# Mixture of experts on one core: the second block of an expert becomes a 64-slot block that carries both halves of the split operand in one stationary tile

## The chip, the cores and the metric

The kernel runs on one core of one Trainium2 chip (trn2). The metric is the device time of one execution in microseconds; the median of three runs is used, and a profiled execution stands beside it. Lower is better.

## What is computed

One decoder layer over 2048 tokens of 1024 channels, in float32: RMSNorm, a combined projection, rotary differential attention beside sliding-window attention, an output projection with residual, RMSNorm, a hierarchical mixture of experts with residual, and a final RMSNorm. The part that the change touches is the mixture:

```
el_sel = expert logits of the token's top group (8 of 32 experts)
v2, i2 = top_k(el_sel, 2); gates = softmax(v2) * p_top     # two experts per token
h   = silu(x_e @ w_gate[e]) * (x_e @ w_up[e])              # 1024 -> 512
y_e = h @ w_down[e]                                        # 512 -> 1024
out[token] += gate * y_e                                   # for both experts of a token
```

4096 (token, expert) pairs are spread over 32 experts, whose weights are 6 MB each. The number of tokens of an expert is known only on the chip.

## The kernel before, in words

Every engine has its own instruction stream; they meet at semaphores, and an engine works its stream strictly in order.

*Lists.* While the output projection runs, `choose` and `place` (L1170 to L1240, VectorE) find each token's two experts and its rank in each, and `scatter` (L1379) writes (row, gate, final row) into `slots_scratch`, a list with `SLOT_BLOCKS` = 16 blocks of 128 slots per expert, filled beforehand with padding rows (numbers from SEQ on). `block_table` (L1242) counts the blocks of 128 that each expert needs, at least one, and leaves the running sums in `starts` and `ends`.

*Precision.* A product in full precision is three matmuls in a reduced float32 format: `split_product` (L57) issues hi × w_lo, lo × w_hi and hi × w_hi. So each weight piece exists as a high and a low copy: ScalarE makes the high one (`highs`, L1835), VectorE the low one (`low`, L1877). An expert has 12 pieces (4 of gate, 4 of up, 4 of down); SyncE loads them in pairs into `raw_pieces` (L1581, L1706), each pair as soon as the low copy of the pair before it in that place is made.

*Experts.* `over_experts` (L1664) walks the experts on each engine. All blocks of an expert but the last run with `replaced` false; in the last, the weights of the next expert replace those in use, piece by piece. One block `b` is, in order of each engine:

- TensorE (L1954): gate product into `g_ps` (24 matmuls of 512 columns), up product into `u_ps` in two halves (48 of 256 columns) with `turn_h(b, 0)` inside the second, `turn_x(b + 1)` for the next block (8 transposes), then it waits for `y_ready` of the block before and runs the down product into `y_ps` (24 of 512) with `turn_h(b, 1)` after its first piece.
- ScalarE (L1834): highs(0), `square(b)` of a finished block of rows (L1818), highs(1, 2), silu into `hid`, highs(3, 4, 5), `copy_hT(b, 0)`, highs(6), `copy_xT(b + 1)`, `copy_hT(b, 1)`, highs(7 to 10), then y scaled by the gates in `own`, highs(11).
- VectorE (L1906): lows(0, 1, 2), `normalize(b)` of the finished rows into `final`, `hidden` and `split_hT` for each half between further lows, `split_xT(b + 1)`, lows(6 to 11).
- GpSimd (L1768) issues all indirect DMAs and works them off one at a time: wait for `x_in` of b, `gather(b + 1)` of x rows, `add(b)` (accumulating store of the y of block b − 1 into `acc_scratch`), `scale(b)`, `store(b)` of `final` into the output, `move_on(b)`, which waits until the add has landed, then the copy of the next slots into `own`, and `fetch_whole(b)`, the fetch of the rows that are now complete, which square and normalize of the next block use.

A token is complete once the higher of its two experts has been added; other rows carry a row number from SEQ on and are skipped by the DMA's bounds check in store and fetch. `gather` and `add` have no such check before: they move padding rows too.

Of the kernel before, what the change touches and what calls it, by code (L numbers as in the profile page):

```python
# [523 lines left out]
def attention(nc, sem, qk_d, v_d, lambdas, sinks, ident, passed, masks_d, o_d, mix_d, acc_d, n2_d, slots_d, empty_d,  # L524
# [57 lines left out]
    with ExitStack() as ctx:  # L582
# [103 lines left out]
        with nc.Block() as block:  # L686
            @block.sync
            def _(sp):
# [18 lines left out]
                for m, (kind, h, i) in enumerate(ORDER):  # L707
# [16 lines left out]
                    if (h, i) == (1, 1):  # L724
                        for rows in (acc_d, n2_d):
                            sp.dma_start(rows[SEQ:SEQ + P, :].rearrange("p (a b) -> p a b", a=8),
                                         zero[:, :, :].to_broadcast([P, 8, D // 8])).then_inc(cleared, 16)
                        sp.dma_start(slots_d.rearrange("(a b) c -> a (b c)", a=16),
                                     empty_d.rearrange("(a b) c -> a (b c)", a=16)).then_inc(cleared, 16)
# [266 lines left out]
SLOT_BLOCKS = SEQ // P  # L996
# [3 lines left out]
def output_projection(nc, sem, x, o_d, mix_d, wo_hi, wo_lo, wo_raw, wo_split, subln_g, norm2_g, w_rg, b_rg, w_re, b_re,  # L1000
                      ident, power, tables_d, n2_d, acc_d, slots_d, starts, ends, w_d, wg, wu,
# [10 lines left out]
    with ExitStack() as ctx:  # L1012
# [52 lines left out]
        home = sb("home5", [P, TOPK])  # L1065
        place_to = sb("place5", [P, TOPK])
# [8 lines left out]
        end_row = sb("end_row", [1, E])  # L1075
# [48 lines left out]
        PLACE = 12  # L1124
        PLACED = TILES * PLACE

        with nc.Block() as block:
            @block.vector
            def _(dve):
# [77 lines left out]
                def place(t, s):  # L1207
# [7 lines left out]
                    dve.tensor_scalar(home[:, :], eidx_f[:, s, :], float(SLOT_BLOCKS), None, ALU.mult)\  # L1215
# [8 lines left out]
                    dve.tensor_scalar(rank_block[:, :], rank[:, :], 7, None, ALU.arith_shift_right).then_inc(place_step, 1)  # L1224
# [6 lines left out]
                    dve.scalar_tensor_tensor(out=dest[:, t, :], in0=rank_block[:, :], scalar=1.0 - P * LISTED,  # L1231
                                             in1=place_to[:, :], op0=ALU.mult, op1=ALU.add).then_inc(place_step, 1)
# [3 lines left out]
                    dve.wait_ge(place_step, base + 10)  # L1236
                    dve.reciprocal(pair[:, t, 0, 1:2], den[:, :]).then_inc(place_step, 1)
                    dve.wait_ge(place_step, base + 11)
# [3 lines left out]
                def block_table():  # L1242
                    dve.wait_ge(counted, TILES + 1)
                    dve.tensor_scalar(count_i[0:E, :], count_ps, float(P - 1), None, ALU.add).then_inc(place_step, 1)
                    dve.wait_ge(place_step, PLACED + 1)
                    dve.tensor_scalar(nb_i[0:E, :], count_i[0:E, :], 7, None, ALU.arith_shift_right)\
                        .then_inc(place_step, 1)
                    dve.wait_ge(place_step, PLACED + 2)
                    dve.tensor_scalar(nb[0:E, :], nb_i[0:E, :], 1.0, None, ALU.max).then_inc(place_step, 1)
# [3 lines left out]
                    dve.tensor_copy(starts[0:1, :], start_row[:, :]).then_inc(place_step, 1)  # L1253
                    dve.tensor_scalar(end_row[:, :], start_row[:, 1:], -1.0, None, ALU.add).then_inc(place_step, 1)
                    dve.wait_ge(place_step, PLACED + 6)
                    dve.tensor_copy(ends[0:1, :], end_row[:, :])

                low_swa(0, 0)
                dve.wait_ge(early_in, 16)
# [281 lines left out]


MAX_TOK = 1e30
BLOCKS = 64
FF = 512
KF = FF // P

# [588 lines left out]
```

## Time and profile before

| | us |
|---|---|
| median of 3 runs (lowest, highest) | 2107.91 (2102.77, 2109.08) |
| profiled execution, its own time | 2109.44 |
| its span, first to last instruction | 2107.5 |
| TensorE busy in the span | 1989.9 (94%) |
| VectorE, ScalarE, GpSimd busy | 1323.2, 1157.9, 833.3 |

The span is what the trace shows; the time of the execution is 1.9 us longer. Busy times overlap, so they don't add up to the span, and matmuls are pipelined: an instruction's duration is longer than the distance to the next one's start. Which engine decides must be read stretch by stretch. The experts run from about 1222 us to the end; projection and attention come before and are not touched, apart from the list building.

### The profile page before, as it was taken

What the parts mean: (1) busy time and instruction counts of PE and PEld (TensorE: products, weight loads), DVE (VectorE), ACT (ScalarE), POOL (GpSimd) and SP (SyncE); (2) the same over time, 40 slices, a digit from 0 to 9 for tenths busy, and PEclk for the clock granted to TensorE, in tenths of its full rate; (3) what the DMA queues carried; (4) which work ended last, traced back from release to release, by engine and by line L of the source; (5) the groups of instructions that cost most, each with busy time, mean ns of one, the idle gap of its engine ahead of it and who ended that gap; (6) DMA issues with size and microseconds to landing.
All of it is one profiled execution on the core that took longest, in us unless ns stands there. A gap on an engine that the chain in (4) does not pass through costs nothing. (4 is left out here: it accounts for less than half of the span.)

```text
span 2107.5 us, 39825 instructions
## 1 busy us (share of the span) xinstructions
PE 1989.9 (94%) x12627; PEld 1696.8 (81%) x12628; DVE 1323.2 (63%) x2411; ACT 1157.9 (55%) x2421; POOL 833.3 (40%) x1024
## 2 busy tenths in 40 slices
PE   7999999979999999989999688999999999999997
PEld 5888888857777787868778577888888888888886
DVE  5333333338888888845565568777776667795763
ACT  4211111128888889853333267666666657674662
POOL 2322222213656644431332344444444434443443
PEclk9999999989999999999999899999999999999999
DMA  7433333365363543224544579988889988997863
GB/s 224 148 117 120 118 120 121 112 182 151 106 171 99 132 107 91 69 70 161 183 137 150 199 269 367 327 283 299 301 287 313 327 266 295 345 373 241 303 209 87
DMA packets 230708, 420.62 MB, mean 200 GB/s; under 512 B 27290, under 2 KB 165146, under 8 KB 206529
## 3 DMA queue, kind: packets, MB, share of 16 engines
q1 hardware_dynamic: 201312, 351.34, 48.8%
q0 software_dynamic: 29296, 68.03, 12.7%
q8 instruction: 54, 0.88, 0.2%
q14 instruction: 46, 0.37, 0.1%
HBM read 344.35 MB, written 110.41 MB: 216 GB/s over the span
## 5 line engine op out<-in xcount | busy, mean ns | idle before, releaser
L742 ACT ACTIVATE prob<-score,nmax 128x512 f32<-128x512 f32 (+3 forms) x464 | 263.8, 578 | 25.8 <-DVE nmax L892 25.4
L60 PE MATMUL proj<-w_in_lo,n1T_hi 128*128 128x512 f32 (+1 forms) x640 | 243.9, 381 | 3.4 <-DVE w_in_lo L245 3.3
L62 PE MATMUL proj<-w_in_hi,n1T_hi 128*128 128x512 f32 (+1 forms) x640 | 238.8, 373 | 0.0
L892 DVE TENSOR_REDUCE nmax<-score 128x2 f32<-128x1024 f32 (+3 forms) x232 | 212.5, 920 | 41.8 <-PE score L940 40.3
L61 PE MATMUL proj<-w_in_hi,n1T_lo 128*128 128x512 f32 (+1 forms) x640 | 238.7, 373 | 0.0
L60 PE MATMUL u_ps<-wu_lo,xT_hi 128*128 128x256 f32 x752 | 216.9, 288 | 0.0
L61 PE MATMUL u_ps<-wu_hi,xT_lo 128*128 128x256 f32 x752 | 213.4, 284 | 0.0
L62 PE MATMUL u_ps<-wu_hi,xT_hi 128*128 128x256 f32 x752 | 213.4, 284 | 0.0
L1879 DVE TENSOR_TENSOR wg_lo<-raw_pieces,wg_hi 128x1024 fp32r<-128x1024 f32 x124 | 148.0, 1221 | 92.3 <-ACT wg_hi L1840 92.3
L807 POOL TENSOR_SCALAR prob<-prob,scale,lam 128x512 f32<-128x512 f32 (+3 forms) x168 | 136.8, 826 | 154.4 <-DVE scale L879 144.8
L264 DVE TENSOR_TENSOR cosx<-proj,rope_sb 128x512 f32<-128x512 f32 (+1 forms) x64 | 37.8, 591 | 213.3 <-PE proj L62 209.5
L60 PE MATMUL y_ps<-wd_lo,hT_hi 128*128 128x512 f32 x376 | 155.5, 414 | 0.0
L1879 DVE TENSOR_TENSOR wd_lo<-raw_pieces,wd_hi 128x1024 fp32r<-128x1024 f32 x128 | 148.0, 1219 | 10.7 <-ACT wd_hi L1863 10.7
L759 ACT COPY aT<-aT_ps 128x512 f32<-128x512 f32 (+3 forms) x232 | 122.2, 527 | 53.0 <-PE aT_ps L957 51.1
L957 PE MATMUL aT_ps<-ident,prob 128*128 128x128 f32 x792 | 131.0, 281 | 18.5 <-DVE prob L898 14.5
L62 PE MATMUL y_ps<-wd_hi,hT_hi 128*128 128x512 f32 x376 | 147.4, 392 | 0.0
L61 PE MATMUL y_ps<-wd_hi,hT_lo 128*128 128x512 f32 x376 | 147.0, 391 | 0.0
L60 PE MATMUL g_ps<-wg_lo,xT_hi 128*128 128x512 f32 x376 | 146.5, 390 | 0.1
L61 PE MATMUL g_ps<-wg_hi,xT_lo 128*128 128x512 f32 x376 | 146.4, 389 | 0.0
L62 PE MATMUL g_ps<-wg_hi,xT_hi 128*128 128x512 f32 x376 | 146.4, 389 | 0.0
L61 PEld LDWEIGHTS u_ps<-wu_hi,xT_lo 128*128 128x128 f32 x752 | 144.7, 192 | 1.8
L60 PEld LDWEIGHTS u_ps<-wu_lo,xT_hi 128*128 128x128 f32 x752 | 144.4, 192 | 1.8
(261 smaller groups left out, 5176.8 us busy)
## 6 DMA issues: line engine op xcount, KB each, us to landing
raw_pieces<-in_w_down SPq DMA_DIRECT2D x64, 1024.0 KB, 10.6
raw_pieces<-in_w_gate SPq DMA_DIRECT2D x62, 1024.0 KB, 8.2
raw_pieces<-in_w_up SPq DMA_DIRECT2D x62, 1024.0 KB, 7.7
qk_scratch<-qkT SPq DMA_DIRECT2D x94, 256.0 KB, 2.6
xT_sb<-in_xT SPq DMA_DIRECT2D x16, 512.0 KB, 5.0
h<-in_x SPq DMA_DIRECT2D x16, 512.0 KB, 6.5
acc_scratch<-h SPq DMA_DIRECT2D x16, 512.0 KB, 3.1
n_scratch<-n SPq DMA_DIRECT2D x16, 512.0 KB, 5.6
```

What stands on the lines that cost most here:

```text
L60: pe.matmul(out, hi, w_lo, start=first, stop=False)
L61: pe.matmul(out, lo, w_hi, start=False, stop=False)
L62: return pe.matmul(out, hi, w_hi, start=False, stop=last)
L264: dve.tensor_tensor(cosx[:, slot, 0:heads, :], src, cos.to_broadcast([P, heads, HD]), ALU.mult)
L742: act.activation(prob[:, n % RING, c, 0:w], score[:, n % BUFS, c, 0:w], ACT.Exp, bias=nmax[:, c, n:n + 1], accum_out=part[:, c, n:n + 1]). ...
L759: act.copy(aT[:, u % TURNED, 0:w], aT_ps[:, 0:w]).then_inc(aT_ready, 1)
L807: ins = pool.tensor_scalar(slot[:, 1, :], slot[:, 1, :], scale[:, 1, u:u + 1], lam[:, 5:6], ALU.mult, ALU.mult)
L892: dve.tensor_reduce(nmax[:, :, n:n + 1], score[:, n % BUFS, :, 0:w], AX.X, ALU.max, negate=True).then_inc(max_ready, 1)
L957: mm = pe.transpose(aT_ps[:, n * P:(n + 1) * P], prob[:, u % RING, c, b * P:(b + 1) * P], ident[:, :])
L1879: dve.tensor_tensor(piece(LO, k), raw_piece(raw, k), piece(HI, k), ALU.subtract)\
```

## The change

1. *Blocks.* An expert with n tokens gets one full block (ranks 0 to 127) and max(0, ceil(n/64) − 2) small blocks of 64 ranks, which run before the full one. The list has 31 blocks per expert, laid out block-major; `starts` holds running sums of small blocks, `ends` is gone.
2. *Small block.* The slots of a small block are loaded twice, into partitions 0 to 63 and 64 to 127, so the gather brings each row twice. `xT` holds high and low copies side by side, and the columns 64 to 191 of it are (high of the second copy, low of the first): one stationary tile with both. Two matmuls (× w_lo, × w_hi) give the high part's product in 64 output partitions and the low part's in the other 64. `fold` (two identities of 64 stacked) adds and transposes the two parts in one float32 matmul each. For y, ScalarE scales the one half into `y_part`, VectorE adds the other.
3. *Padding* rows are skipped by bounds checks in gather and add; x is cleared once at the start. In `own` of a small block the first 64 slots are overwritten with padding.
4. *Order.* GpSimd: store and fetch_whole stand before add in every block. ScalarE: the square stands behind silu. VectorE: normalize stands behind split_xT in full blocks; it stays on VectorE in small ones too.
5. `place` has one dependent operation more, and GpSimd reads two counts more per full block.

```diff
+HP = P // 2
+SLOT_BLOCKS = 1 + (SEQ - P) // HP
...
             def expert(e, replaced):
+                first = small_count(eng, e)
+                last = small_count(eng, e + 1)
                 with eng.If(first < last):
+                    with eng.Fori(first, last) as n:
+                        small_block(n + e, e, n, last - n)
+                full_block(last + e, e, replaced)
...
 (GpSimd)
+                def one_block(b, after):
                     pool.wait_ge(x_in, b * 16 + 16)
                     pool.sem_inc(passed, 1)
                     gather(b + 1, within(after))
+                    store(b, b * 2 + 4)
+                    fetch_whole(b)
                     add(b)
-                    scale(b)
-                    store(b)
-                    move_on(b)
-                    pool.tensor_copy(own...)
-                    fetch_whole(b)
+                    normal_root(b)
+                def small_block(b, e, n, left):
+                    one_block(b, (left - 1) * N_EXPERTS + e)
+                    aim_store(b)
+                    move_on(b)
+                    pool.tensor_copy(own[:, :], slots[:, within(left * N_EXPERTS + e), :]).then_inc(own_ready, 1)
+                    pool.wait_ge(own_ready, b * OWN_STEPS + (OWN_STEPS + 1))
+                    pool.tensor_copy(own[0:HP, 0:3:2], pads[0:HP, 0:3:2]).then_inc(own_ready, 1)
+                    pool.wait_ge(own_ready, (b + 2) * OWN_STEPS)
+                def full_block(b, e, replaced):
+                    smalls = small_count(pool, e + 2) - small_count(pool, e + 1)
+                    one_block(b, smalls * N_EXPERTS + (e + 1))
+                    aim_store(b)
+                    move_on(b)
+                    pool.tensor_copy(own[:, :], slots[:, within(e), :]).then_inc(own_ready, OWN_STEPS)
...
 (ScalarE)
+                def small_block(b, e, n, left):
+                    act.wait_ge(g_done, b + 1)
+                    act.copy(hid[:, :], g_ps[:, :]).then_inc(part_out, 1)
+                    act.wait_ge(y_ready, b + 1)
+                    act.wait_ge(u_done, b * 2 + 1)
+                    act.copy(u_part[:, 0:HALF], u_ps[:, 0, 0:HALF]).then_inc(part_out, 1)
+                    square(b)
+                    act.wait_ge(h_turned, b * 2 + 2)
+                    act.activation(act_g[:, :, :], fold_ps[:, 0:KF, :], ACT.Silu).then_inc(silu_ready, 1)
+                    act.wait_ge(u_done, b * 2 + 2)
+                    act.copy(u_part[:, HALF:], u_ps[:, 1, 0:HALF]).then_inc(part_out, 1)
+                    copy_xT(b + 1)
+                    act.wait_ge(y_done, b + 1)
+                    act.wait_ge(own_ready, (b + 2) * OWN_STEPS)
+                    act.activation(y_part[HP:P, :], y_ps[0:HP, :, :], ACT.Copy, scale=own[0:HP, 1:2]).then_inc(y_scaled, 1)
 (full_block)
-                    highs(0)
-                    square(b)
-                    highs(1, 2)
+                    highs(0, 1, 2)
                     act.activation(hid[:, :], g_ps[:, :], ACT.Silu).then_inc(silu_ready, 1)
+                    square(b)
                     highs(3, 4, 5)
                     copy_hT(b, 0)
...
 (VectorE)
+                def small_block(b, e, n, left):
+                    small_hidden(b, 0)        # act_g * up, its high copy, its low copy
+                    small_hidden(b, 1)
+                    split_xT(b + 1)
+                    normalize(b)
+                    dve.wait_ge(y_done, b + 1)
+                    dve.wait_ge(y_scaled, n + 1)
+                    dve.scalar_tensor_tensor(out=y[HP:P, :], in0=y_ps[HP:P, :, :], scalar=own[HP:P, 1:2],
+                                             in1=y_part[HP:P, :], op0=ALU.mult, op1=ALU.add).then_inc(y_ready, 1)
...
 (TensorE)
+                def packed_product(out, packed, w_hi, w_lo, first, last):
+                    pe.matmul(out, packed, w_lo, start=first, stop=False)
+                    return pe.matmul(out, packed, w_hi, start=False, stop=last)
+                def fold_parts(out, raw, ks):
+                    for i, k in enumerate(ks):
+                        mm = pe.matmul(out[:, i, :], raw[:, k * P:(k + 1) * P], fold[:, :], start=True, stop=True)
+                    return mm
```

TensorE's small block runs gate, up with the six folds of gate and of the first up half inside the second half, turn_x, the two folds of the second up half, and down, all as `packed_product`.

## Rows read from the trace of the kernel before

**Rows 1.** Busy time by stretch: us, busy and count of PE, PEld, DVE, ACT, POOL; clock, DMA, GB/s.
```profile
1222.00:2086.00 864.00, 849.26 (x5064) 753.89 (x5063) 612.03 (x653) 565.53 (x699) 381.00 (x469) 1.00 0.86 294
...
1237.00:1337.00 100.00, 94.28 (x542) 83.46 (x541) 87.72 (x91) 79.35 (x96) 46.72 (x48) 0.97 0.99 359
```
**Rows 2.** Chain of waits, turns of x and first down matmul: start us, us, what.
```profile
1236.09 0.87 PE xT_ps L1943 x8
...
1335.86 0.87 PE xT_ps L1943 x8
...
1516.84 0.87 PE xT_ps L1943 x8
...
1552.83 0.87 PE xT_ps L1943 x8
1553.70 0.24 PE y_ps L60
```
**Rows 3.** Chain of waits in a block of the first run of single blocks.
```profile
1244.73 12.32 DMA acc_scratch<-y,own
...
1258.71 8.50 DMA whole<-acc_scratch,whole_at
...
1271.71 1.28 DVE final L1897
```
**Rows 4.** Landings: adds issued 1525.47 and 1543.45, fetches 1258.71 and 1217.68; all adds, all fetches.
```profile
acc_scratch<-y,own POOLq DMA_INDIRECT x1, 12.1
...
acc_scratch<-y,own POOLq DMA_INDIRECT x1, 6.1
...
whole<-acc_scratch,whole_at POOLq DMA_INDIRECT x1, 8.5
...
whole<-acc_scratch,whole_at POOLq DMA_INDIRECT x1, 2.4
...
DMA to landing us min/median/max: 6.0/11.7/12.8
...
DMA to landing us min/median/max: 2.2/4.5/9.9
```
**Rows 5.** Groups of instructions, 1222 to 2086 us: count, busy us, mean ns, idle before.
```profile
L1831 ACT CAST hT_hi<-g_ps 128x256 fp32r<-128x256 f32 x47 | 17.5, 373 | 71.6 <-PE g_ps L1951 71.6
```
**Rows 6.** Timeline of TensorE, the router's products and parts of a block: start us, us.
```profile
1165.55 1.95 PE L1446 MATMUL small_ps<-w_router_sb,n2T 128*128 128x36 f32 x16
...
1529.78 0.28 PE L60 MATMUL u_ps<-wu_lo,xT_hi 128*128 128x256 f32 x1
...
1532.90 0.28 PE L62 MATMUL u_ps<-wu_hi,xT_hi 128*128 128x256 f32 x1
...
1541.26 0.39 PE L60 MATMUL g_ps<-wg_lo,xT_hi 128*128 128x512 f32 x1
...
1545.34 0.39 PE L60 MATMUL g_ps<-wg_lo,xT_hi 128*128 128x512 f32 x1
```
**Rows 7.** Timeline of GpSimd in a second block of a pair.
```profile
1538.20 0.19 POOL L1776 COPY own<-slots 128x3 int32 x1 [0.29 <-POOL whole_at L1764]
...
1541.16 0.98 POOL L1722 DMA_INDIRECT x<-n_scratch,fetch  x1 [0.81 <-issue]
1543.45 1.58 POOL L1729 DMA_INDIRECT acc_scratch<-y,own  x1 [1.31 <-issue]
```
**Rows 8.** Timeline of SyncE's queue.
```profile
1525.88 2.60 SPq L1582 DMA_DIRECT2D raw_pieces<-in_w_down  x2
```
**Rows 9.** Timeline of ScalarE.
```profile
1543.85 1.05 ACT L1821 ACTIVATE sq<-whole 128x1024 bf16<-128x1024 f32 x1
...
1556.56 2.95 ACT L1840 CAST wd_hi<-raw_pieces 128x1024 fp32r<-128x1024 f32 x3
```
**Rows 10.** Chain of waits, GpSimd's reads of two counts.
```profile
1485.05 0.29 POOLq L1667
...
1485.69 0.28 POOLq L1668
```
**Rows 11.** Timeline of GpSimd at the start of the experts.
```profile
1212.73 0.18 POOL L1718 COPY fetch<-slots 128x1 int32<-128x1 int32 x1 [5.22 <-DMA own<-in_empty]
```

More of the change, by code:

```diff
@@ L1252, in block_table @@
                     dve.wait_ge(place_step, PLACED + 4)
[L1253 to L1256, printed above, removed]
+                    dve.tensor_copy(starts[0:1, :], start_row[:, :])
                 low_swa(0, 0)
@@ L1543 @@
 MAX_TOK = 1e30
-BLOCKS = 64
+SMALL_BLOCKS = 64
 FF = 512
@@ L1582, in load_pair, with experts @@
     eng.dma_start(raw[:, 2 * j:2 * j + 2, :].rearrange("p a b -> p (a b)"), source_pair(w_d, e, j)).then_inc(raw_in[j], 16)
-def experts(nc, sem, n2_d, acc_d, slots_d, empty_d, final_g, power, out, w_gate, w_up, w_down, ident, passed, wg, wu, starts, ends, hi_ready,
+def experts(nc, sem, n2_d, acc_d, slots_d, empty_d, final_g, power, out, w_gate, w_up, w_down, ident, passed, wg, wu, starts, hi_ready,
             lo_ready, raw, raw_in):
@@ new lines, in _ @@
+                listed = slots_d.rearrange("(p b) c -> p (b c)", p=P)
+                slot = slots[:, :, :].rearrange("p b c -> p (b c)")
+                SMALL = slice(3 * N_EXPERTS, None)
+                pool.dma_start(slot[:, 0:3 * N_EXPERTS], listed[:, 0:3 * N_EXPERTS]).then_inc(slots_in, 16)
+                for half in range(2):
+                    pool.dma_start(slot[half * HP:(half + 1) * HP, SMALL], listed[HP:, SMALL]).then_inc(slots_in, 16)
+                for padding in (own, pads):
+                    pool.dma_start(padding[:, :], empty_d.rearrange("(p b) c -> p b c", p=P)[:, 0, :]).then_inc(own_free, 16)
@@ L1783, in _ @@
+                pool.memset(x[:, :], 0.0).then_inc(x_cleared, 1)
                 pool.memset(y[:, :], 0.0).then_inc(y_ready, 1)
+                pool.tensor_tensor(fold[:, :], ident[:, 0:HP], ident[:, HP:], ALU.add).then_inc(fold_ready, 1)
+                first_smalls = small_count(pool, 1)
                 pool.wait_ge(own_free, 32)
-                gather(0, 0)
+                pool.wait_ge(slots_in, 48)
+                pool.wait_ge(x_cleared, 1)
+                gather(0, within(first_smalls * N_EXPERTS))
@@ L1789, in _ @@
                 pool.tensor_copy(final_at[:, :], own[:, 2:3].bitcast(I32)).then_inc(at_ready, 1)
-                pool.wait_ge(at_ready, 4)
-                pool.indirect_dma_start(whole[:, :], None, acc_d, bass.IndirectOffsetOnAxis(ap=whole_at[:, :], axis=0),
-                                        bounds_check=SEQ - 1, oob_is_err=False).then_inc(whole_in, 16)
-                pool.indirect_dma_start(out, bass.IndirectOffsetOnAxis(ap=final_at[:, :], axis=0), final[:, :], None,
-                                        bounds_check=SEQ - 1, oob_is_err=False).then_inc(stored, 16)
-                pool.sem_inc(own_ready, 1)
-                over_experts(pool, one_block)
+                pool.sem_inc(own_ready, OWN_STEPS)
+                over_experts(pool, small_block, full_block)
                 blocks = block_count(pool)
+                store(blocks, blocks * 2 + 4)
+                fetch_whole(blocks)
                 pool.wait_ge(x_in, blocks * 16 + 16)
                 pool.wait_ge(x_turned, blocks + 2)
-                pool.wait_ge(own_ready, blocks + 1)
+                pool.wait_ge(own_ready, (blocks + 1) * OWN_STEPS)
                 pool.sem_inc(passed, 1)
@@ L1808, in _ @@
                 pool.tensor_tensor(last_stat[:, 2:3], last_stat[:, 1:2], power[:, 0:1], ALU.pow).then_inc(last_step, 1)
-                store(blocks)
+                store(blocks + 1, blocks * 2 + 5)
                 pool.wait_ge(last_step, 5)
```

177 lines of the change are left out of this document (123 added, 54 removed).

## The prediction

> **What bounds the kernel now.** I read first the busy shares by stretch. From 1222 to 2086 us, 41% of the span, the experts run: TensorE is busy for 849 of 864 us at a granted clock of 1.00, and the DMA engines for 0.86 of it [rows 1]. Then the chain of waits: where nothing disturbs it, one block takes 18.0 us from one turn of x to the next (1516.84, and two blocks on 1552.83), all of it TensorE [rows 2]. 47 blocks of 18.0 would be 846 us, so some 20 us are stalls. The chain shows the commonest: an accumulating store of 12.32 us, a fetch of finished rows of 8.50 us, then ScalarE's square with its casts and `hid` behind it, then `final` on VectorE, and only then TensorE [rows 3]. So TensorE bounds most blocks, but GpSimd's serial loop (add, landing, own, fetch, gather) is close behind it, and in the run of single blocks from 1237 to 1337 us the DMA engines stand at 0.99 [rows 1].
>
> Each add lands either 12.1 us after its issue, while weight loads of SyncE are in flight, or 6.1 us when none are [rows 4]. Latency goes with the weights in flight more than with rows: expert 0 completes no token (a token is complete at the higher of its two experts), yet its fetch of zero valid rows took 8.5 us; the first of all fetches, which names padding rows only, took 2.4.
>
> **Which blocks change.** Routing the given inputs through the reference gives 80 to 168 tokens per expert. 17 experts have at most 128 and keep one block; 15 have 129 to 168 and had two blocks of 128 (32 + 15 = 47, the count of a once-per-block cast [rows 5]). After the change each of the 15 has one small block (2 to 40 tokens, 271 in all), ahead of its full one. None needs two.
>
> **TensorE's part.** Matmuls of 512 columns start 0.227 us apart ((1545.34 − 1541.26)/18), those of 256 columns 0.120 us apart ((1532.90 − 1529.78)/26) [rows 6]. A small block issues two products where the full one issues three: 16 × 0.227 (gate) + 32 × 0.120 (up) + 16 × 0.227 (down) = 11.1 us. The turn of x stays, 0.87. The 4 transposes of hid go (0.4 us) and 8 products with `fold` come. These are true float32 products, whose nearest rows are the router's: 8 of them, recorded as 16, in 1.95 us, 0.24 each; the lower bound is a transpose, 0.87/8 = 0.11 [rows 2, 6]. I take 0.24, the same kind of operation: 1.95 us. Sum 13.9 us (12.8 with the lower bound) against 18.0. Alone this gives −4.1 × 15 = **−61.5 us**.
>
> **What it adds in the pair.** Zero is the first gate matmul of the small block; its model in the trace is the block that starts at 1541.26 [rows 6].
> - Add of the preceding full block's y: issued at 1543.45, so at 2.2 [rows 7]. Weights are in flight at the small block, which follows a block that replaces weights: in the block before the model's, also the first of its pair (from 1523.3), SyncE issued the last two loads in the 2.6 us from 1525.88 [rows 8], and the add took 12.1. It lands at 14.3.
> - whole_at and own copies: that add was issued at 1525.47 and landed at 1537.6, and own was copied at 1538.20 [rows 4, 7], 0.8 with the copy's length; the new copy of `pads` and its wait repeat that step, 0.5. Own is there at 15.6, but TensorE finished the small block at 13.9.
> - ScalarE's y_part (1.1) and VectorE's y (1.3, priced by `final`, same width [rows 3]) follow: 18.0. TensorE needs this y only 12.4 us into the next block. ScalarE's first three highs (2.95 [rows 9]) queue behind y_part and end 5.8 us into the full block, when the gate product ends too; VectorE's lows (0, 1, 2) queue behind y and end at 21.6, hidden at 22.0, 1.6 ahead of the turn of hid. Nothing is lost, and little slack left.
> - GpSimd is behind. Before, `store` waited inside the add's flight and the fetch of finished rows went out 0.9 us after own. Now gather, store, fetch_whole stand in this order after own, and `full_block` reads two more counts, 0.64 each (1485.05 to 1485.69 [rows 10]). An indirect DMA holds GpSimd for about 1.0 (0.98 at 1541.16) and needs 0.7 to 0.9 ahead: from own to gather, with one such DMA and one copy between, 2.96 went by [rows 7]. So from own at 15.6: two counts and branch 1.6, copy and gap 1.0, gather and gap 1.7, store and gap 1.8 to 2.2, and fetch_whole goes at about 22.1. Landing takes 2.4 to 8.5; the median of all is 4.5 [rows 4]. At 26.6, 12.7 us into the full block.
> - ScalarE's square(b) now stands between silu and highs(3, 4, 5) and waits for the fetch of its own block; before, it waited for one issued a block earlier. Behind it: square 1.05, three highs 2.95, copy_hT 0.37, the split of the same size 0.4, handovers 0.2: 5.0 [rows 5, 9]. The down product may start at 17.7, where it started at 12.4 (1553.70 − 1541.26 [rows 2, 6]). **Stall 5.3.**
>
> So the pair lasts 13.9 + 18.0 + 5.3 = 37.2, or by the chain itself 2.2 + 12.1 + 1.3 + 6.5 + 4.5 + 5.0 + 5.6 = 37.2, against 36.0. Each fold being dearer or cheaper changes nothing in it; only the add's landing and the fetch's do. With an add at 6.1 the stall is nil (31.9, the lower end); with 12.1 and a fetch of 8.5 the pair is 41.2 (the upper end). One feedback counts the other way: a stalled full block delays lows 3 to 11 and with them the weight requests, so that fewer are in flight when the next small block's add goes. I take 11.0 for the add, nearer to 12.1 because the median of all 47 adds is 11.7 [rows 4], and get 36.1: 15 × 0.1 = **+2 us** in place of −61.5.
>
> **Single blocks.** Loop of GpSimd in the contended state now: own to add 9.7 (four counts 2.5 and branch 0.5, copy and gap 1.2, gather 1.7, store 1.9, fetch 1.9), flight 12.1, copies 0.8: 22.6; skipped padding (271 of 2176 rows) takes at most 0.6 off. Before, in the first run of singles, five turns of x took 1335.86 − 1236.09, 20.0 each [rows 2]. Nine singles follow a single: between 0 and +2.6, I take +1, **+9**. The other eight follow a pair with own early; between 0 and +3, I take +0.6, **+5**. Eight small blocks follow a single, whose fetch takes up to the 8.5 of [rows 4]: issued at 3.5, it lands by 12, square, silu and the fold of the second half wait where TensorE arrives at 9: 0 to +4, I take +1, **+8**.
>
> **Start, end, padding.** The start gains three loads of slots (the list doubles from 512 to 992 entries a partition) where GpSimd waited 5.22 for the loads, a memset of x and `fold` ahead of the spin; gather(0) waits for them: 0 to +6, I take **+4** [rows 11]. In block 0 store and fetch stand behind gather(1), which waits for the turn of x: square late, **+3**. Gone are stalls by normalize ahead of hidden, which is now behind split_xT: 0 to −20, I take **−8**; skipping padding (1920 rows less in adds, 1649 less in gathers, 14.6 MB of the 67 MB of GpSimd's queue) **−3**, since single runs sit at the DMA's limit. The thirteenth step of `place` is one small VectorE operation per tile beside TensorE's projection: 0 (0.2 if the last tile shows it). The larger prefill of slots_scratch runs beside attention, where the page's slices give DMA shares of 0.3 to 0.6: 0.
>
> Sum: +2 + 9 + 5 + 8 + 4 + 3 − 8 − 3 = +20. The profiled run took 2109.4 (span 2107.5 and 1.9 around it), the median of the runs is 2107.9: **2129 us**.
>
> **A page against this.** The Trainium skill, DMA: Bandwidth & Descriptors, section "Anatomy of one DMA", fits one DMA of this path as 2.0 us plus its bytes by 436 GB/s. By that a small block's add (18 rows, 74 KB) would take an estimated 2.2 us and a full one 3.2, and the chain above would vanish: the lower end of the first rival below. The trace agrees only where no weights are in flight (2.4 us for a fetch of no rows) and differs beside them (8.5 for none, 12.1 for the add) [rows 4]. The same page, "Queues, rings and completion order", says that an engine alternates between queue rows packet by packet, which fits the second.
>
> **Rivals.**
> - *TensorE keeps its gain* (faster). If adds in small blocks land in 8 us, because by the time they go fewer weights are in flight, own is there at 11.5, fetch_whole goes at 18.0 and lands at 22.5, the down product waits 1.2: pair 33.1, −2.9 × 15 = −43; singles and smalls ±0, start +7, padding −3: 2070. For it: 6.1 without weights, DMA share down by 14.6 MB. Against: the median add is 11.7 [rows 4], and at most 15 of the 47, those issued in a pair's second block, went out without weights in flight. It decides below a flight of 9.8: there the pair is 34.8, −18 in all against the +18 of the other terms. With no stall at all: 2109 − 61 + 7 = 2055.
> - *GpSimd's loop everywhere* (much slower). Flight 12.1 in pairs (37.2: +18), fetch 6.5 (+30 more), nine singles +2.2 (+20), eight +2 (+16), eight smalls +2.5 (+20), start +7, and the −11 of the last part: +100, 2209. It needs no relief by the feedback.
> - *No change*: pairs at 35 (−15), the rest +18: +3, 2112, within the 0.3% (6.3 us) that a measurement of this kernel can about tell from no change.
> That the small path is not taken is excluded by the counts.
>
> **Chances.** Forecast (2116 to 2165) 0.48, faster rival 0.34, loop rival 0.12, no change 0.06. Faster 0.34, same 0.06, slower 0.60. Signs are mixed, so: the likeliest case alone spans 2116 to 2165; the range for 8 in 10 is 2057 to 2178.
>
> **What would show it.** Right: in two-block experts, ScalarE's square of the full block idle before it, released by the DMA of whole, 12 to 14 us into the block; the down product 3 to 6 us late; 16 gate and 32 up products in 13.9 us; no DVE final ahead of hid. Wrong: adds under 9 us in small blocks, fetch_whole issued before 6 us into the full block, or full blocks at 18.0 behind small ones. If folds cost 0.11, only the small block gets shorter, not the pair.

## The result, and the profile after

The changed kernel takes 2248.99 us (median of 4 runs, 2246.48 to 2252.17), the kernel before 2108.49 beside it: ratio 1.067, interval 1.065 to 1.070. The forecast was 2129, its range ended at 2178. The direction was right and the size was not: +141 us in place of +21. The profiled run took 2250.33 with a span of 2248.4.

The page's first line and the experts' stretch (columns as in [rows 1]):

```profile
PE 1993.4 (89%) x12327; PEld 1679.0 (75%) x12328; DVE 1344.8 (60%) x2470; ACT 1163.8 (52%) x2436; POOL 871.9 (39%) x1044
```

```profile
1227.00:2222.00 995.00, 854.79 (x4771) 739.34 (x4771) 629.88 (x697) 571.34 (x715) 410.38 (x484) 0.92 0.72 239
```

Against [rows 1] TensorE is now idle for 140 us of the stretch (15 before), at a clock of 0.92 (1.00), and the DMA share fell from 0.86 to 0.72: no engine is at its limit on average, so the time is in waits. (An average only: in stretches like 1709 to 1719 us, below, the DMA engines are full.) What TensorE waited for (us, times, longest), and the group of ScalarE's square:

```profile
PE y_ps L60 <- DVE hT L1950: 96.1, 25, 9.5
PE g_ps L2043 <- ACT y_part L1888: 41.1, 12, 7.8
```

```profile
L1864 ACT ACTIVATE sq<-whole 128x1024 bf16<-128x1024 f32 x48 | 50.7, 1057 | 202.3 <-DMA whole<-acc_scratch,whole_at 202.3
```

Nearly all of TensorE's idle time (137 of 140 us) stands ahead of a down product, where hT is late (25 full blocks, 96 us), or ahead of the last folds of a small block, where ScalarE's copy of the up product is late (12, 41 us). Both copies stand behind ScalarE's square in its queue, and the square stood 202 us for the fetch of finished rows (45.5 us before). A stalled block, by the chain of waits:

```profile
1685.06 12.46 DMA acc_scratch<-y,own
...
1702.70 1.26 POOL fetch L1729
...
1706.45 1.64 issue
1708.52 11.09 DMA whole<-acc_scratch,whole_at
1720.78 0.93 ACT wg_hi L1901
1721.71 1.89 ACT wu_hi L1901 x2
1723.91 0.43 DVE hT L1950
...
1733.36 1.13 ACT y L1916
...
1735.71 12.23 DMA acc_scratch<-y,own
```

and GpSimd from one copy of own to the next in the same block:

```profile
1699.23 0.19 POOL L1812 COPY own<-slots 128x3 int32 x1 [0.26 <-POOL whole_at L1779]
1702.68 1.28 POOL L1729 COPY fetch<-slots 128x1 int32 x1 [3.26 <-issue]
1704.82 1.19 POOL L1733 DMA_INDIRECT x<-n_scratch,fetch  x1 [0.87 <-POOL fetch L1729]
1706.32 1.90 POOL L1770 DMA_INDIRECT out<-final,final_at  x1 [0.30 <-issue]
1708.52 1.96 POOL L1749 DMA_INDIRECT whole<-acc_scratch,whole_at  x1 [0.30 <-issue]
1710.78 2.54 POOL L1741 DMA_INDIRECT acc_scratch<-y,own  x1 [0.31 <-issue]
...
1722.65 0.37 POOL L1779 COPY whole_at<-own 128x1 int32<-128x1 int32 x1 [0.79 <-DMA acc_scratch<-y,own]
1723.28 0.19 POOL L1812 COPY own<-slots 128x3 int32 x1 [0.26 <-POOL whole_at L1779]
```

From one add to the next but one (1685.06 to 1735.71) two blocks go by in 50.7 us, 25.3 each, where the first run of single blocks before took 20.0 [rows 2]. This two-block ring is: 14.2 us from the add to own, 9.3 from own to the fetch (counts 3.3, fetch list 1.3, gather, store, gaps), 11.1 of the fetch's flight, 4.3 until VectorE makes hT, then 9 for a down product that takes 5.9 at full clock, then y and the next add. GpSimd's own loop, from own at 1699.23 to own at 1723.28, takes 24.1 us: the add goes 11.5 after own, where it went 5.3 after it in [rows 7], and lands 11.6 later. The clock in that block (TensorE alone: us, busy, clock, DMA share, GB/s):

```profile
1709.00:1715.00 6.00, 6.00 (x52) 1.00 1.00 382
1715.00:1719.00 4.00, 0.10 (x1) 1.00 1.04 352
1719.00:1724.00 5.00, 0.00 (x0) 0.60 0.43 89
1724.00:1727.00 3.00, 2.43 (x6) 0.50 0.95 309
1727.00:1730.00 3.00, 3.00 (x10) 0.50 0.75 224
```

After some 9 us of waiting TensorE runs at its lower level, 1.2 GHz, for the first half of the down product. Landings of the changed kernel (median us, all blocks; [rows 4] had 11.7 for adds and 4.5 for fetches):

```profile
x<-n_scratch,fetch POOLq DMA_INDIRECT x48, 5.1
whole<-acc_scratch,whole_at POOLq DMA_INDIRECT x48, 7.4
acc_scratch<-y,own POOLq DMA_INDIRECT x47, 11.3
```

An unstalled small block, TensorE's first gate product, folds, turn of x, first down product and the next block's first:

```profile
1774.32 0.39 PE L2038 MATMUL g_ps<-wg_lo,xT 128*128 128x512 f32 x1
...
1780.93 1.00 PE L2043 MATMUL fold_ps<-fold,hid 128*128 128x64 f32 x8
...
1783.22 1.04 PE L2025 MATMUL xT_ps<-ident,x 128*128 128x128 f32 x8
...
1784.53 0.50 PE L2038 MATMUL y_ps<-wd_lo,hT 128*128 128x512 f32 x1
...
1788.37 0.40 PE L60 MATMUL g_ps<-wg_lo,xT 128*128 128x512 f32 x1
```

14.05 us, the 13.9 of the forecast. The table gives all runs, with mean block lengths in us (from a block's first gate product to the next block's). A pair is the two blocks of one expert, S the first of them and F the second; a single is the only block of its expert. The ratio is given by its 95% interval:

| kernel | median us | ratio to before | S | F | single |
|---|---|---|---|---|---|
| before | 2108.5 | | 18.2 | 18.0 | 19.1 |
| changed | 2249.0 | 1.065 to 1.070 | 18.3 | 22.9 | 22.7 |
| e1 fetch early | 2204.6 | 1.044 to 1.050 | 20.7 | 18.3 | 21.7 |
| e2 square late | 2248.2 | 1.064 to 1.073 | 22.4 | 18.3 | 22.6 |
| e3 both | 2248.1 | 1.065 to 1.071 | 22.1 | 18.3 | 23.0 |
| e4 old blocks, new order | 2221.0 | 1.053 to 1.061 | 20.5 | 18.1 | 23.2 |
| e5 small blocks, old order | 2114.4 | 1.004 to 1.009 | 14.7 | 21.5 | 19.3 |
| e6 e1 + add ahead of store | 2251.7 | 1.069 to 1.073 | 21.4 | 18.5 | 23.8 |
| e7 add first, fetch late | 2498.9 | 1.186 to 1.192 | 23.7 | 25.4 | 30.2 |
| e9 e6 + add ahead of gather | 2343.2 | 1.114 to 1.119 | 23.3 | 19.0 | 26.4 |
| e10 before, gather in flight | 2158.8 | 1.023 to 1.028 | 19.9 | 18.2 | 20.6 |
| e11 e5, gather in flight | 2171.9 | 1.031 to 1.037 | 16.1 | 19.8 | 22.7 |
| e12 store moves nothing | 2247.7 | 1.064 to 1.072 | 17.8 | 23.4 | 22.2 |
| e13 light weights | 2093.6 | 0.990 to 0.996 | 14.0 | 21.5 | 18.4 |
| e15 before, both places late | 2274.1 | 1.079 to 1.085 | 23.5 | 18.0 | 23.4 |
| e16 before, middle final | 2124.9 | 1.007 to 1.012 | 19.0 | 18.1 | 19.3 |
| e17 old GpSimd order | 2285.8 | 1.083 to 1.088 | 22.3 | 20.2 | 23.5 |
| e18 e17, middle final | 2122.3 | 1.005 to 1.011 | 17.5 | 18.6 | 19.6 |
| e19 e1, middle final | 2173.9 | 1.028 to 1.034 | 17.0 | 20.1 | 22.5 |
| e20 TensorE kept busy | 2262.1 | 1.072 to 1.077 | 18.2 | 23.7 | 22.5 |

The medians are of 4 to 6 runs, of 2 in e12 and 3 in e13. The kernel before, run again beside each group, had medians of 2101.7 to 2108.5, so the text takes differences to before within a group, and differences between rows of two groups are good to some 7 us.

### The profile page after: what moved, and what is told of

Its sections match the earlier page's. It is cut to its first block and busy times, and to the rows that moved or that the text cites. A ratio compares the mean times of both kernels' runs of the same rounds, so it can differ in the third digit from the quotient of the medians.

```text
span 2248.4 us, 39887 instructions
## 1 busy us (share of the span) xinstructions
PE 1993.4 (89%) x12327; PEld 1679.0 (75%) x12328; DVE 1344.8 (60%) x2470; ACT 1163.8 (52%) x2436; POOL 871.9 (39%) x1044
## 5 line engine op out<-in xcount | busy, mean ns | idle before, releaser
L60 PE MATMUL y_ps<-wd_lo,hT 128*128 128x512 f32 x256 | 121.7, 475 | 96.2 <-DVE hT L1950 96.1
L1864 ACT ACTIVATE sq<-whole 128x1024 bf16<-128x1024 f32 x48 | 50.7, 1057 | 202.3 <-DMA whole<-acc_scratch,whole_at 202.3
L60 PE MATMUL u_ps<-wu_lo,xT 128*128 128x256 f32 x512 | 147.2, 287 | 0.0
L1939 DVE TENSOR_TENSOR wu_lo<-raw_pieces,wu_hi 128x1024 fp32r<-128x1024 f32 x124 | 145.9, 1218 | 0.0
L61 PE MATMUL u_ps<-wu_hi,xT 128*128 128x256 f32 x512 | 144.3, 282 | 0.0
L62 PE MATMUL u_ps<-wu_hi,xT 128*128 128x256 f32 x512 | 144.1, 281 | 0.0
L60 PEld LDWEIGHTS y_ps<-wd_lo,hT 128*128 128x128 f32 x256 | 56.3, 220 | 113.0 <-issue 102.4
L60 PEld LDWEIGHTS proj<-w_in_lo,n1T_hi 128*128 128x128 f32 x640 | 121.1, 189 | 25.5 <-issue 3.6
L975 PE MATMUL o_ps<-v_sb,aT 128*128 128x128 f32 x1088 | 137.4, 277 | 1.6 <-ACT o_swa L774 1.5
L62 PEld LDWEIGHTS proj<-w_in_hi,n1T_hi 128*128 128x128 f32 x640 | 121.0, 189 | 23.1
L61 PEld LDWEIGHTS proj<-w_in_hi,n1T_lo 128*128 128x128 f32 x640 | 121.2, 189 | 20.6
```

The lines of the kernel that those rows point to most:

```text
L60: pe.matmul(out, hi, w_lo, start=first, stop=False)
L61: pe.matmul(out, lo, w_hi, start=False, stop=False)
L62: return pe.matmul(out, hi, w_hi, start=False, stop=last)
L975: mm = pe.matmul(o_ps[:, i % 2 * DV:(i % 2 + 1) * DV], aT[:, u % TURNED, b * P:(b + 1) * P], v[:, h % 2, j // P + b, :], start=(u == FIRST ...
L1864: act.activation(sq[:, :], whole[:, :], ACT.Square, scale=1.0 / math.sqrt(D), accum_out=ss[:, :]).then_inc(ss_ready, 1)
L1939: dve.tensor_tensor(piece(LO, k), raw_piece(raw, k), piece(HI, k), ALU.subtract)\
```

## The experiments

### First: fetch, square, or the blocks themselves (e1 to e4)

```
e1  one_block: gather, store, add, root (no fetch_whole here)
    after the copy of own: + fetch_whole(b + 1);  before the loop: + fetch_whole(0)
e2  full: square(b) behind copy_hT(b, 1);  small: square(b) behind copy_xT(b + 1)
e3  both
e4  before.py:  one_block: gather, store of b - 1, fetch_whole(b), add, scale, aim, move_on, own
    ScalarE: square(b) behind silu;  VectorE: normalize(b) behind split_xT
```

> The changed kernel, with the fetch of finished rows (fetch_whole) issued at the end of the block before, right behind the copy of own, instead of behind gather and store of the block that squares it. Nothing else is moved. Theory A (order): in the changed kernel TensorE stalled 148 us ahead of down products and lost some 50 us more to the lower clock behind those stalls, because ScalarE's square waits for a fetch of its own block. The fetch now goes about 9 us earlier, square finds its rows there, and most of this goes: 2080 to 2140 us. Theory B (GpSimd's loop): the loop of own copy, gather, store, add and the add's flight of 11 to 12 us bounds the blocks whatever the place of the fetch: 2200 to 2250. Theory C (the small blocks themselves are dear, by folds, halves and copies): no change, 2240 to 2255.

> The changed kernel, with ScalarE's square moved back: in a full block behind copy_hT of both halves, in a small block behind copy_xT. The fetch stays where the change put it. Theory A: hid and its casts no longer wait for the fetch, so the stall ahead of the down product goes; what stays is that VectorE's final, and with it the next block's store, fetch and add, come as late as before or later. 2110 to 2190 us, and the square's idle time no longer stands in front of a down product. Theory B: 2200 to 2250. Theory C: 2240 to 2255.

> The changed kernel with both moves: fetch at the end of the block before, square behind the casts of hid. Theory A: both ends of the wait are apart by most of a block, down products are not held up; TensorE at its own pace would give 2048, and the start (5 us later) and what GpSimd's loop leaves in pairs come on top: 2060 to 2130 us. Theory B: 2200 to 2250, as its add still lands 12 us after the issue. Theory C: 2240 or more.

> The kernel before, with 47 blocks of 128 slots, but with the change's order of the steps that every block has: GpSimd issues gather, the store of the block before, the fetch of finished rows, then the add; ScalarE squares behind silu; VectorE makes final behind split_xT. No small blocks, no skipped padding. Theory A: the order alone costs most of what was lost; every other contended block stalls by 5 to 10 us ahead of its down product: 2170 to 2260 us. Theory B (the loop is only too long for the shorter small blocks; a full block of 18 us hides it): 2105 to 2130. Theory C: 2105 to 2115.

The order alone, on the old blocks, costs 117 us (e4), so most of the loss has nothing to do with small blocks; "the blocks are dear" is out as the main cause. But theory A as I wrote it held in e4 alone: the early fetch gives back only some 40 us (e1, in theory B's range), square late alone gives nothing (e2), and together with the early fetch it takes those 40 us away again (e3). Theory B, GpSimd's loop alone, is out by e4: full blocks do not hide it. What took the place of the old wait in e1 (all engines' waits, us, times, longest):

```profile
POOL final_at L1764 <- DMA out<-final,final_at: 149.9, 36, 7.7
POOL whole_at L1779 <- DMA acc_scratch<-y,own: 144.9, 46, 5.2
...
PE xT_ps L2026 <- DMA x<-n_scratch,fetch: 107.7, 31, 6.6
POOL whole L1749 <- DVE final L1958: 102.9, 25, 7.6
```

TensorE waits for x instead of hT, since GpSimd issues the gather behind own, and from one copy of own to the next it takes 22.4 us in one block of that trace (1313.69 to 1336.06: own to add 8.8, flight 11.9) and 24.5 on average in singles. And the fetch itself waits for final. The wait had two owners, and taking one away showed the other.

### Where the loop can be cut (e5 to e9)

```
e5  changed blocks, list and padding; GpSimd: gather, add, root, store, move_on, own, fetch_whole
    ScalarE: square ahead of silu (small: first);  VectorE: normalize ahead of hidden
e6  e1, and add(b) ahead of store
e7  changed kernel: gather, add, store, fetch_whole
e9  e6, and add(b) ahead of the counts and of gather
```

> The changed kernel's small blocks, doubled list and skipped padding, but the steps of a block in the order of the kernel before: GpSimd issues gather, add, then store inside the add's flight, then own, then the fetch; ScalarE squares at the start of a block, VectorE makes final ahead of hid. Theory A (GpSimd's loop from own to own sets the pace, and the change made it longer by putting store and fetch ahead of the add): the loop is 20 us where weights are in flight, as before, and 14 where not. Two blocks of an expert need 34 in place of 32 of TensorE and 36 before: 2104 + 5 (start) - 15 x 2 = about 2080, range 2060 to 2115. Theory B (small blocks are dear in themselves, +28 us on top of the order as the run of the old blocks in the new order suggests): 2120 to 2140.

> The changed kernel with the fetch of finished rows at the end of the block before, and the add directly behind gather, ahead of the store. Theory A: the early fetch alone left a loop of 22.4 us (own to add 8.8, flight 12.1, copies 1.4). Without the store's 2.3 us it is 20.1, which is the loop before: singles 20 us in place of 22, pairs shorter by 2 to 4: 2204 - 17 x 2 - 15 x 3 = about 2125, range 2090 to 2150. Rival (order of the adds is nothing, the flight of 12 us alone): 2190 to 2205.

> The changed kernel with the add directly behind gather, ahead of the store and of the fetch; the fetch stays in the block that squares its rows. Theory A: the loop of own to own is 20.1 us in place of 24.3, but the fetch goes 2.3 us later after gather, so square, hT and the down product wait longer in every stalled block; the chain of fetch, square, hT, final, store is now the longer one: 2200 to 2240. If only the loop counted, it would be 2125 like the run with both; if only the square's wait counted, 2260 or more.

> As the run with the early fetch and the add directly behind gather, but with the add as the first DMA of the block, ahead of the two extra counts and of the gather of x. Theory A: loop 18 us or less where y is ready (the gather's 1.7 us and the counts leave it), but the gather goes behind y, so x may come up to 2 us late for its turn. Between 2070 and 2120, under the run with the add behind gather by 0 to 40 us. Rival (the gather of x is as critical as the add): equal or slower by up to 30 us.

e5 is 13 us slower than before, at the upper end of theory A's range (2060 to 2115): the small blocks in the old order are no gain and hardly a loss. TensorE saves its 3.5 us in S (14.7) and loses them in F (21.5), which waits for hid, and hid for final, 44.5 us in all (14.7 us before). e6, e7 and e9 missed the ranges of theory A by 100 to 260 us, all on the same point (e7 is covered only by its open-ended "2260 or more"). In e6 GpSimd:

```profile
1304.24 2.56 POOL L1741 DMA_INDIRECT acc_scratch<-y,own  x1 [0.30 <-issue]
1307.11 1.02 POOL L1770 DMA_INDIRECT out<-final,final_at  x1 [0.30 <-issue]
...
1319.38 1.18 POOL L1764 COPY final_at<-whole_at 128x1 int32<-128x1 int32 x1 [9.89 <-DMA out<-final,final_at]
```

The add lands at 1316.7, and the store issued 2.9 us behind it at 1319.2, 12.1 us after its issue. In the new order own waits for this block's own store, so whatever is put ahead of the store is paid again; in the old order own waits for the store of a block earlier. In e9 a gather issued 4.3 us behind the add lands after 12.0 us, 3.8 us behind the add; in e7 the fetch behind add and store takes up to 12.6. Moving the add forward does not shorten a loop in which others stand behind it.

### Is it bytes, order in the queue, or the weights (e10 to e13)

```
e10 before.py: store(b), then gather(b + 1) inside the add's flight, then move_on, own, fetch_whole
    (own's rows copied to a small tile one block earlier)
e11 the same on e5
e12 changed kernel: store's index tile is pads[:, 2:3], so no row is written
e13 changed kernel: SyncE loads [:, 0:256] of each pair's 2048 columns from expert 2 on
```

> The kernel before, with one thing moved on GpSimd: the gather of the next x is issued inside the flight of the add (behind the store) and no longer behind own and the fetch of finished rows; the rows of own are copied to a small tile first, so that the copy of own and the fetch follow the gather. Theory D (the pace of a contended block is the chain own, issue, add, flight, own): the gather's 2.9 us leave the chain, singles at 20.0 come down to 18.0 to 18.5, most of the 22 us of stalls go: 2080 to 2093 us. Theory E (GpSimd's DMA queue is served in order and its four transfers of a block need about 20 us beside weight loads, whenever they are issued): no change, 2098 to 2108.

> The small blocks of the changed kernel with the old order of the steps (the run of 2114 us), and the gather of the next x inside the flight of the add. Theory D: the chain of a block is 17 us beside weights, and a pair needs no more than TensorE's 32: 2114 less 15 x 3 to 4 and less 17 x 1: 2040 to 2075, faster than both kernels. Theory E: the queue still has its transfers to serve, 2100 to 2115.

> The changed kernel, its store of finished rows aimed at padding rows in every block, so that the instruction, its wait and its place stay, and it moves no rows (the finished rows are left unwritten, except those of the last block's own store). Theory E (transfers of one queue follow each other): the add behind it lands 3 to 4 us sooner and the fetch 2 to 3: 2150 to 2200 us. Theory D (only issue and flight count): the issue stays, 2235 to 2250.

> The changed kernel, but SyncE loads only an eighth of each pair of weight pieces from expert 2 on (256 of 2048 columns; the rest of the piece keeps the values of an earlier expert). Instructions, waits and order are the same. If the weight loads beside GpSimd's transfers make the flights long: adds land in 6 us in place of 11.3, fetches in 2 to 3 in place of 7.4; the loop is then 11.5 + 6 + 1 = 18.5 us, no single stalls by more than 1, and the whole takes 2080 to 2140 us. If the flights are long for another reason (serial issue, the rows themselves): 2200 to 2250.

Both theories of e10 and e11 fell: they are 54 and 58 us slower than what they start from. The gather now waits for the turn of x, 82 us in e10, and own and the fetch behind it go later. e12 changes nothing, as theory D said: a store that moves no rows leaves the fetch at 7.7 us and the add at 11.4 (7.4 and 11.3 above), so neither waits for the store's bytes; the store itself lands in 2.9 us (median) in place of 3.8. e13, which falls into the range announced for it, shows what makes most of the flights' length:

```profile
whole<-acc_scratch,whole_at POOLq DMA_INDIRECT x48, 3.9
...
acc_scratch<-y,own POOLq DMA_INDIRECT x47, 7.3
```

With an eighth of the weight bytes in flight and the same instructions, adds land in 7.3 us and fetches in 3.9, S runs at 14.0 and singles at 18.4, and some 150 us go. Only F stays long, 21.5, with TensorE waiting 31 us in all for hT: the serial part alone (S's add, own, and gather and store ahead of the fetch) is enough to hold up the square there. So the order of the steps and the weight loads beside them act together: the old order hides the long flights, the new one does not.

### Which part of the order (e15 to e19)

```
e15 before.py: square(b) behind silu, normalize(b) behind split_xT; GpSimd as before
e16 before.py: square(b) behind silu, normalize(b) behind split_hT(b, 0)
e17 changed kernel, GpSimd as in e5, square and normalize as changed
e18 e17, normalize(b) behind split_hT(b, 0) (small: behind the first half)
e19 e1, normalize(b) placed as in e18
```

> The kernel before, with only ScalarE's square moved behind silu and VectorE's final behind split_xT, as in the change; GpSimd keeps its order (add, store, own, fetch). Theory A (GpSimd's new order carries the loss, by putting the fetch 8 us later): square no longer stands in front of silu, final no longer in front of hid; own may come 1 to 2 us later, since it stands behind the store, which waits for final: 2090 to 2125 us. Theory F (the place of square and final carries the loss, since hT and the next x wait behind them): 2150 to 2220.

> As the run before it, but with final behind split_hT of the first half, and not behind split_xT. Theory A: the store and own come 3 us sooner than there, hid does not wait: equal to the kernel before or up to 15 us faster, 2088 to 2108. Theory F: 2130 to 2200.

> The changed kernel with only GpSimd's order put back (gather, add, root, store, own, fetch); square stays behind silu and final behind split_xT. Theory A: the loss of the order goes nearly whole, 2100 to 2135, near the 2114 of the small blocks in the old order. Theory F: 2180 to 2250.

> As the run before it, with final behind the first half of hT in full and small blocks. Theory A: stalls of hid on final, 4.5 us in a block where weights are in flight, are gone and own is no later: 2075 to 2110, at or under the kernel before. Theory F: 2150 to 2230.

> The changed kernel with the fetch at the end of the block before (the run of 2205 us), and VectorE's final moved from behind split_xT to behind the first half of hT. In the run without this, GpSimd's fetch waited 103 us for final, and the fetch, gather, store and add are issued in that order. If the place of final carries what is left of the order's loss, the fetch goes up to 4 us sooner in every second block: 2140 to 2180 us. If the chain of own, fetch, gather, store, add (22.4 us where weights are in flight) carries it, no more than 10 us go: 2195 to 2210.

Theory A of e15 and e17, that GpSimd's order alone carries the loss, is refuted: put back alone it makes things worse (2286 against 2249), since store, and own behind it, then wait for a final that comes late. Theory F named the place but not the size: e15 and e17 lie 54 and 36 us above its ranges, e16 and e18 between those of the two theories. GpSimd in e15:

```profile
1306.40 1.15 POOL L1755 DMA_INDIRECT out<-final,final_at  x1 [10.71 <-DVE final L1896]
...
1308.17 0.75 POOL L1776 COPY own<-slots 128x3 int32 x1 [0.39 <-POOL whole_at L1764]
```

Its add had landed at 1303.5, so own is 4 us late here; over all blocks the store waited 427 us for final, 132 before. With final five instructions earlier on VectorE the same kernels take 2125 and 2122: the place of one VectorE instruction of 1.28 us is worth 149 and 163 us. And e19 takes some 31 us off e1 by the same move, within the range given for the place of final. So I read the place of final and GpSimd's order as a pair: final behind split_xT forces the store into the next block, and the store there forces fetch and add back. No version that loads all its weights beats the kernel before; e5 comes nearest.

### Is the low clock on the path (e20)

```
small:  turn_x(b + 1);  + spin(pe, g_ps[:, 128:256], ident, 20)
full:   turn_x(b + 1);  + with pe.If(first < last): spin(pe, fold_ps[:, 0:2, :], ident, 26)
```

> The changed kernel, in which TensorE fills its waits in the experts with two blocks: 20 transposes of the identity behind the turn of x in a small block (about 2.2 us), 26 behind the turn of x in the full block that follows (about 2.9 us); where it would have waited anyway these cost nothing. In the changed kernel 22 of those 29 blocks stall, and their down products then take 1.4 to 2.8 us longer than 5.7 (3.5 in the small ones) at a granted clock of 0.5. If that lower clock is on the path, their down products come down to 5.7 and 3.5, 15 to 30 us go and the fillers of unstalled blocks cost 10 to 15: 2225 to 2245 us. If the clock is only a symptom (GpSimd's loop sets the pace): 2249 to 2265, with shorter down products and longer stalls.

It takes 13 us more, a number in the range of "only a symptom", but the run does not separate the two. Down products get shorter, from 4.6 to 3.9 us in S and from 7.1 to 6.3 in F, and they start later, by 0.6 in S and by 1.8 in F, which is more than F gains. Part of the delay is the fillers themselves: where no block waits, S goes from 14.0 to 16.1 us and F from 18.3 to 21.1, some 22 us in nine blocks, of which all but 13 came back elsewhere. So how much of the low clock (some 50 us summed over the down products of the changed kernel) is on the path stays open, in pairs as in singles; the stalled chain above has one slow down product in its ring.

## Why the prediction was wrong

In short: the prediction followed the wait through the fetch of finished rows in the full block of a pair alone. Single blocks and small blocks got a bounded allowance from GpSimd's loop of 22.6 us instead, taken at +1 or less; measured, that loop takes 25.0 us in singles, the small blocks stall too, and both together make nearly all of the 120 us that the forecast missed. By its own terms, each against the same blocks:

- **Small block 13.9 (TensorE −61.5).** Right: 14.05 unstalled. Six folds take 1.26 us, 0.21 each, against 0.24.
- **The pair's chain, 37.2.** The mechanism and its parts in F were right: own to fetch 7.1 us (6.5), flight 4.7 (4.5), square 10.9 to 13.1 us into the block in nine of the 14 F measured (12.7), S's add 11.5 (12.1). The announced sign, square idle behind silu and no final ahead of hid, is there, though 12 to 14 us into the block in four only. That F lasted 22.6 on average, the last one included (23.3), is in part luck: behind five of the six small blocks of at most 15.8 us F lasted 24.4 to 26.3, with down products of 7.2 to 8.4 us at the low clock in place of 5.7, and behind a late small block it was shorter, since own then came earlier in F. For the same reason a sign announced for "wrong", the fetch issued before 6 us into F, is met in ten of 15.
- **"One feedback counts the other way … I take 11.0".** Hardly any relief came: adds in small blocks took 11.5 on average (11.7 before), 0.5 above the 11.0 taken, 8 us over the pairs. A small miss.
- **"Eight small blocks follow a single … I take +1", and none of the rest stalls.** Failed. Small blocks behind a single lasted 20.0, those behind a pair 16.3: over 13.9 that is 6.1 and 2.4. ScalarE's square stands there ahead of silu and of the second half, and waits for a fetch that is issued 8.4 us after own and takes 8.8 (means of the 15). The pair's sum had S at TensorE's own time, with no stall. With the rest of the pair, pairs cost +4.6 each, +69, where pair and smalls stood at +10.
- **"Nine singles follow a single, +1"; eight behind a pair, +0.6.** This step failed. They lasted 25.2 (nine) and 20.0 (seven; block 0 is the eighth), against 19.9 and 18.2 before: +48 and +13, where +14 in all stood in the sum; it missed by 47 us, the pairs with their small blocks by 59. The difference of the loop, 22.6, to 20.0 was treated as an upper bound to be shaded down; it was too low even as a value. The loop itself was mis-sized: own to add takes 11.5 us in the rows above and 12.0 on average in singles, where 9.7 stood, and own to own 24.1 and 25.0, where 22.6 stood. That the mean of all singles is 22.7 is a coincidence of 25.2 and 20.0. And the chain through the fetch (9.8 us from own to fetch, 8.8 of flight, square, hT, down product, y, add), which the prediction walked for F alone, is as long as the loop or longer: 25.3 us a block in the case above.
- **Fetch 4.5, "the median of all".** The median mixes blocks with and without weights in flight. In singles and small blocks it was 8.8, as [rows 3] (8.5) had shown; only in F was it 4.7.
- **Start +4.** 5.4 (first gate product at 1229.8 against 1224.4), the wait for the list and pads. **Block 0's late square +3:** block 0 took 18.4, so nothing.
- **End: no term.** The store and fetch of the last final stand ahead of the last gather of x, which goes at 2229.89, 3 us after the last down product, where it went 5 us ahead of it before. The end grew by 5.4 (21.0 against 15.6 from the last block's end).
- **Gone stalls −8.** The waits for hid ahead of turn_h went, 14.7 us, and showed up as worse ones. **Padding −3:** e5's singles, with padding skipped, are no shorter than before (19.3 and 19.1); not tried alone.
- **TensorE's clock: no term.** 0.92 in the experts (1.00 before). It makes the down products of F 1.4 us and those of singles 0.8 us longer on average; how much of that is on the path is open (e20).

Sum: +48 +13 +69 +5.4 +5.4 = 141, the measured difference. The rival "GpSimd's loop everywhere" (2209, chance 0.12) named the mechanism, a loop that no feedback relieves, and was itself 40 short: it gave singles +2.2 with the same loop of 22.6 and had no term for the end. It got little weight because the medians of adds and fetches seemed to leave room for relief.

The Trainium skill's DMA: Bandwidth & Descriptors, "Anatomy of one DMA", does not cover this state: with light weight loads the medians (7.3 for adds and 3.9 for fetches) move toward the estimates of 2.2 to 3.2 worked out from its fit, with full ones they are 11.3 and 7.4. "Queues, rings and completion order" says that an engine alternates between queue rows; e13 agrees in that less weight traffic on one queue shortens the flights on another.

What stays open: how much of the low clock is on the path, and why a transfer issued behind an add lands only with or after it although a fetch and an add do not wait for the bytes of a store ahead of them. Whether small blocks would win with fewer GpSimd transfers per block was not tried.

## What to carry to other kernels

When a step that every block has is moved behind others in a queue, walk the whole ring once (own, counts, gather, store, fetch, its flight, square, hT, product, y, add, its flight) for each kind of block, and take the longest ring as the price, not as a bound to shade down. Use the flight of the state in which that block runs, not the median of all. Before placing an instruction "out of the way" on an idle engine, list which queue's head waits for it: here one scaling of 1.28 us, placed a few microseconds later, was worth 149 us in one kernel and 163 in another.

## What the runs showed of the hardware

- An indirect DMA's flight here depends mostly on the weight loads in flight: an eighth of the weight bytes took adds from 11.3 to 7.3 us and fetches from 7.4 to 3.9 (medians, e13). A store of no rows left the fetch and the add behind it as they were and itself landed in 2.9 us in place of 3.8 (medians, e12).
- Beside weight loads, transfers issued 3 to 4 us behind an add landed 2 to 4 us after it: a store after 12.1 us (e6), a gather after 12.0 (e9). Just ahead of an add, in e1, a gather issued at 1318.95 took 9.2 and a store issued at 1320.27 took 9.4, and both landed before it.
- After a wait of 9 us TensorE's granted clock was 0.50, that is 1.2 GHz, for some 6 us of the following down product, which took 8.3 us from its first to its last start in place of 5.7 (up to 8.5 in other blocks of that kernel).
